# A projection's output tiles copied out of PSUM by ScalarE instead of VectorE, in a hybrid decoder layer

## Chip, cores and metric

One core of a Trainium2 chip runs the whole layer as one program. The metric is the device time of one execution in microseconds (us). The kernel before takes 3181.49 us, the median of 3 runs (3175.52 to 3181.75).

## What is computed

One decoder layer on 2048 tokens of width 1024, in float32. Only its first part matters here: a norm, one input projection, and a recurrent group (RG-LRU) that works on the projection's first six tiles.

```python
h = rms_norm(x, norm1_gain) * (1.0 + scale1) + shift1
proj = h @ w_in
(xa, ya, fq, fk, fv, ff, gq, gk, gv, glow, gg) = jnp.split(proj, ...)
xa = causal_depthwise_conv(xa, conv_w, conv_b)
out_a = rg_lru(xa, ...) * jax.nn.gelu(ya)
out_b = forgetting_attention(fq, fk, fv, ff, ...)
out_c = gated_linear_attention(gq, gk, gv, glow, gg, ...)
mix = jnp.concatenate([out_a, out_b, out_c], axis=-1) @ w_out
```

`shift1` and `scale1` are parts of `mod = silu(c) @ w_mod + b_mod`, the modulation. The attention, the second projection and a feed-forward part follow; they are not touched.

## The kernel before

The stage is the function `project_in_and_recur`. The tokens are cut into 4 blocks of 512 (index b). In each block the projection makes 24 tiles of 128 features (index i), called units; unit j = 24 b + i. Units 0 to 2 of a block are xa, 3 to 5 are ya (the recurrent group), and 6 to 23 are the tiles that later stages read from memory. A unit is 24 matmuls into one of 3 PSUM banks (`g_ps`): for each of 8 row tiles three products, since weight and activation are each split into a high and a low half (lines 77 to 79).

Per unit each engine does the following, in the order in which its own loop is written; every engine's queue runs strictly in that order.

- **SP** issues the load of the weights of unit j+2 into one of 2 buffers of `w_raw` (line 153), once GpSimd has written the lower half of the unit that held that buffer. In step 3 of a block it loads the next block's x. In steps 6 to 11 of blocks 0 and 1, and at the start of block 2, it loads a chunk of `w_mod` (1 MB, line 148), once VectorE has worked off the chunk three before (`modacc_ready`). From step 7 on it issues the store of tile i-1 from `stage` (3 buffers, line 158); the store of tile 23 comes in step 0 of the next block.
- **ScalarE** copies the weights of unit j+2 to `w_hi` (`high`, line 239), which rounds them; this needs the load, and the end of unit j-1, whose buffer it takes. Behind it stand, in some steps, the recurrent group's functions: sigmoids of the gates (lines 289, 290) in steps 6, 8 and 10, tanh and exponentials (297, 298) in step 11, roots (251, 307) in step 15, GELUs (311) in step 16; squares of the next block's x (245) in steps 6 to 9, its norm (257) in steps 16 to 19, and stores of the recurrent group's result to `mix` (318) in steps 20 to 22.
- **GpSimd** writes the lower half, `w_lo = w_raw - w_hi` (line 201), into one of 2 buffers; it needs the end of the unit that used that buffer, two before. It also sums the squares (212) and multiplies for the recurrence (228).
- **TensorE** does the unit when `w_lo` is written and the PSUM bank is free, which is when the copy of the unit three before is done (`evicted`). Behind units 4, 6 and 8 stand the gate products (line 508); the product in step 8 needs the sigmoids that ScalarE computes in step 8. Behind some units stand the column sums of a chunk (`mod_ps`, line 474): the chunk that VectorE worked off in step i-2.
- **VectorE** copies each finished unit out of PSUM (`evict`, line 384): xa and ya to their tiles, 6 to 23 to `stage`. Behind the copies stand convolutions (394, 397), the modulation's chunks in steps 5 to 10 (`modulate`, 348, 351; chunk c needs the column sums of chunk c-2, whose buffer it takes), the recurrence (407 to 426) and the next block's norm (356 to 365).

The order on SP in one step, lines 173 to 184, is this:

```python
if j + RAW < N:
    weights(j + RAW)
...
if (b, i - 1) in chunk_at and chunk_at[b, i - 1] + MW < MOD_CHUNKS:
    chunk(chunk_at[b, i - 1] + MW)
if i >= LRU_UNITS + 1:
    store(b, i - 1)
```

Of the kernel before, what the change touches and what calls it, by code (L numbers as in the profile page):

```python
# [81 lines left out]
def project_in_and_recur(nc, vec, mod, xT, w_mod, w_in, w_gates, consts, vec_in, proj, mix):  # L82
# [18 lines left out]
    with ExitStack() as ctx:  # L101
# [4 lines left out]
        def sem(n):  # L106
            sems.append(ctx.enter_context(nc.semaphore(n)))
            return sems[-1]
# [25 lines left out]
        x_in, sq_ready, ssum_ready, norm_sum, rms_ready, rstd_ready = sem("x_in"), sem("sq_ready"), sem("ssum_ready"), sem("norm_sum"), sem("rms_ready"), sem("rstd_ready")  # L134
        xs_ready, h_hi_ready, h_ready = sem("xs_ready"), sem("h_hi_ready"), sem("h_ready")
        w_sem, hi_ready, lo_ready, unit_done, evicted, stored = many("w_in", RAW), sem("hi_ready"), sem("lo_ready"), sem("unit_done"), sem("evicted"), many("stored", STAGES)
        link, sp_act, rate_ready = sem("lru_link"), sem("lru_sp_act"), sem("rate_ready")
        tap_done, conv_ready, halo, gates_done, sig_done, u_ready = sem("lru_tap_done"), sem("lru_conv_ready"), sem("lru_halo"), sem("lru_gates_done"), sem("lru_sig_done"), sem("lru_u_ready")
        tanh_done, decay_done, gelu_done, inv_link, arg_ready, root_done = sem("lru_tanh_done"), sem("lru_decay_done"), sem("lru_gelu_done"), sem("lru_inv_link"), sem("lru_arg_ready"), sem("lru_root_done")
# [2 lines left out]
        with nc.Block() as block:  # L142
            @block.sync
            def _(sp):
                def chunk(c):
                    if c >= MW:
                        sp.wait_ge(modacc_ready, c - MW + 1)
                    sp.dma_start(mod_w[:, c % MW], w_mod[c]).then_inc(modw_in[c % MW], 16)

                def weights(j):  # L150
                    if j >= RAW:
                        sp.wait_ge(lo_ready, j - RAW + 1)
                    sp.dma_start(w_raw[:, j % RAW], w_in[j % N_PROJ]).then_inc(w_sem[j % RAW], 16)

                def store(b, i):
                    q = OUT_UNITS * b + i - LRU_UNITS
                    sp.wait_ge(evicted, N_PROJ * b + i + 1)
                    sp.dma_start(proj[i, :, cols(b)], stage[:, q % STAGES]).then_inc(stored[q % STAGES], 16)

                sp.dma_start(vec[:], vec_in).then_inc(params_in, 16)  # L160
                for c in range(2):
                    chunk(c)
                sp.dma_start(mean_ones[:], consts[:, C_MEAN * P:(C_MEAN + 1) * P]).then_inc(params_in, 16)
                for c in range(2, FIRST_CHUNKS):
                    chunk(c)
                for j in range(RAW):
                    weights(j)
                for t in range(LRU_T):
                    sp.dma_start(gates[:, :, t], w_gates[:, t].rearrange("g p n -> p g n")).then_inc(gates_in, 16)
                for c in range(FIRST_CHUNKS, FIRST_CHUNKS + MW):  # L170
                    chunk(c)
                for b in range(NBLK):
                    for i in range(N_PROJ):
                        j = N_PROJ * b + i
                        if j + RAW < N:
                            weights(j + RAW)
                        if i == X_AT and b + 1 < NBLK:
                            sp.wait_ge(h_ready, KD * (b + 1))
                            sp.dma_start(x_blk[:], xT[:, :, cols(b + 1)]).then_inc(x_in, 16)
# [4 lines that stand above are left out]
                        if i == 0 and b >= 1:  # L184
                            store(b - 1, N_PROJ - 1)
                store(NBLK - 1, N_PROJ - 1)
                for s in range(STAGES):
                    sp.wait_ge(stored[s], 16 * NBLK * OUT_UNITS // STAGES)
# [45 lines left out]
            def _(act):  # L234
# [39 lines left out]
                act.wait_ge(mod_ready, 1)  # L274
                for k in range(KD):
                    norm_high(0, k)
                for b in range(NBLK):
                    for i in range(N_PROJ):
                        j = N_PROJ * b + i
                        if j + 2 < N:  # L280
                            high(j + 2)
                        if i - 1 in SIG_AT:
                            t = SIG_AT.index(i - 1)
                            v = LRU_T * b + t
                            act.wait_ge(gates_done, v + 1)
                            if b >= 1:
                                act.wait_ge(out_stored[t], 16 * b)
                                act.wait_ge(scanned, v - LRU_T + 1)
                            nc.scalar.activation(r_gate[:, t], gate_ps[:, 0], ACT.Sigmoid, bias=wcol("b_r", t)).then_inc(sig_done, 1)
                            nc.scalar.activation(u_in[:, t], gate_ps[:, 1], ACT.Sigmoid, bias=wcol("b_i", t)).then_inc(sig_done, 1)  # L290
                        if i - 1 == RATE_AT:
                            act.wait_ge(rate_ready, 2)
                            act.wait_ge(sig_done, 2 * LRU_T * (b + 1))
                            if b >= 1:
                                act.wait_ge(scanned, LRU_T * b)
                            for t in range(LRU_T):
                                nc.scalar.activation(inv[:, t], r_gate[:, t], ACT.Tanh, scale=rate[:, t:t + 1]).then_inc(tanh_done, 1)
                                nc.scalar.activation(decay[:, t], r_gate[:, t], ACT.Exp, scale=neg_rate[:, t:t + 1]).then_inc(decay_done, 1)
                        if b + 1 < NBLK and SUM_AT <= i < SUM_AT + KD // 2:
                            for k in (2 * (i - SUM_AT), 2 * (i - SUM_AT) + 1):  # L300
                                square(b + 1, k)
                        if i - 1 == ROOT_AT:
                            if b + 1 < NBLK:
                                root(b + 1)
                            for t in range(LRU_T):
                                act.wait_ge(arg_ready, LRU_T * b + t + 1)
                                nc.scalar.activation(inv[:, t], inv[:, t], ACT.Sqrt).then_inc(root_done, 1)
                        if i - 1 == GELU_AT:
                            act.wait_ge(evicted, N_PROJ * b + LRU_UNITS)
                            for t in range(LRU_T):  # L310
                                nc.scalar.activation(ya[:, t], ya[:, t], ACT.Gelu_apprx_tanh).then_inc(gelu_done, 1)
                        if b + 1 < NBLK and i - 1 in NORM_AT:
                            for k in (2 * NORM_AT.index(i - 1), 2 * NORM_AT.index(i - 1) + 1):
                                norm_high(b + 1, k)
                        if i - 1 in SCAN_AT:
                            t = SCAN_AT.index(i - 1)
                            act.wait_ge(out_ready, LRU_T * b + t + 1)
                            act.dma_start(mix[t, :, cols(b)], out[:, t]).then_inc(out_stored[t], 16)
                for t in range(LRU_T):
                    act.wait_ge(out_stored[t], 16 * NBLK)  # L320

            @block.vector
            def _(dve):
# [44 lines left out]
                def evict(b, i):  # L368
                    j = N_PROJ * b + i
                    if i < LRU_T:  # L370
                        if b >= 1:
                            dve.wait_ge(halo, LRU_T * (b - 1) + i + 1)
                        dst = xa[:, i, PAD:]
                    elif i < LRU_UNITS:
                        if b >= 1:
                            dve.wait_ge(out_ready, LRU_T * b)
                        dst = ya[:, i - LRU_T]
                    else:
                        q = OUT_UNITS * b + i - LRU_UNITS
                        if q >= STAGES:  # L380
                            dve.wait_ge(stored[q % STAGES], 16 * (q // STAGES))
                        dst = stage[:, q % STAGES]
                    dve.wait_ge(unit_done, j + 1)
                    nc.vector.tensor_copy(dst, g_ps[:, j % GB]).then_inc(evicted, 1)

                def convolve(b, t):
                    v = LRU_T * b + t
                    tap = lambda n: xa[:, t, n:n + BLK]
                    dve.wait_ge(evicted, N_PROJ * b + t + 1)
                    dve.wait_ge(made, 4)  # L390
                    if b >= 1:
                        dve.wait_ge(gates_done, v - LRU_T + 1)
# [49 lines left out]
                    norm_low(0, k)  # L442
                for b in range(NBLK):
                    for i in range(N_PROJ):
                        evict(b, i)
                        if i in CONV_AT:
                            convolve(b, CONV_AT.index(i))
                        if (b, i) in chunk_at:
# [17 lines left out]
            def _(pe):  # L466
# [20 lines left out]
                for b in range(NBLK):  # L487
                    for i in range(N_PROJ):
                        j = N_PROJ * b + i
                        pe.wait_ge(lo_ready, j + 1)  # L490
                        if j >= GB:
                            pe.wait_ge(evicted, j - GB + 1)
                        for k in range(KD):
                            if i == 0:
                                pe.wait_ge(h_ready, KD * b + k + 1)
# [1208 lines left out]
```

## Time and profile before

| | us |
|---|---|
| median of 3 runs | 3181.49 |
| the profiled execution | 3181.72 |
| its span in the profile | 3179.7 |
| TensorE busy, whole span | 2820.6 (89%) |
| VectorE busy, whole span | 1278.7 (40%) |
| ScalarE busy, whole span | 1133.8 (36%) |
| GpSimd busy, whole span | 1125.2 (35%) |

The projection runs from the start to about 651 us; its first matmul starts at 60.78 us. In the profile PE is TensorE, DVE VectorE, ACT ScalarE, POOL GpSimd; SPq and ACTq are DMA issues by SP and ScalarE. A busy matmul engine is not one at its peak, since matmuls overlap and their ends are modelled. All times below are from the span's start.

### The profile page before, as it was taken

What the parts mean: (1) busy time and instruction counts of PE and PEld (TensorE: products, weight loads), DVE (VectorE), ACT (ScalarE), POOL (GpSimd) and SP (SyncE); (2) the same over time, 40 slices, a digit from 0 to 9 for tenths busy, and PEclk for the clock granted to TensorE, in tenths of its full rate; (3) what the DMA queues carried; (4) which work ended last, traced back from release to release, by engine and by line L of the source; (5) the groups of instructions that cost most, each with busy time, mean ns of one, the idle gap of its engine ahead of it and who ended that gap; (6) DMA issues with size and microseconds to landing.
All of it is one profiled execution on the core that took longest, in us unless ns stands there. A gap on an engine that the chain in (4) does not pass through costs nothing.

```text
span 3179.7 us, 32939 instructions
## 1 busy us (share of the span) xinstructions
PE 2820.6 (89%) x12351; PEld 2251.4 (71%) x12351; DVE 1278.7 (40%) x1719; ACT 1133.8 (36%) x1557; POOL 1125.2 (35%) x524
## 2 busy tenths in 40 slices
PE   3898999955697879656789999999999999999999
PEld 2686878832576767435568888888888888888887
DVE  6778786345465756466221124111231112321100
ACT  2233343332376757443332223222232222322221
POOL 2445454400121212200234444444444444444443
PEclk9999999975698989756799999999999999999999
DMA  5555634435311110200333343332433234333332
GB/s 211 195 168 175 177 118 138 142 143 161 80 47 48 47 47 4 120 1 14 135 104 99 94 135 110 125 99 94 136 110 125 96 97 130 114 101 94 98 113 87
DMA packets 99704, 344.30 MB, mean 108 GB/s; under 512 B 11030, under 2 KB 12838, under 8 KB 91698
## 3 DMA queue, kind: packets, MB, share of 16 engines
q1 hardware_dynamic: 94960, 333.79, 33.2%
q10 hardware_dynamic: 4496, 8.39, 0.7%
q8 instruction: 88, 1.44, 0.2%
q14 instruction: 64, 0.52, 0.1%
q0 software_dynamic: 96, 0.15, 0.0%
HBM read 293.96 MB, written 48.33 MB: 108 GB/s over the span
## 4 chain that ended last, share of the span: by engine, by line
PE 51%; DVE 1%; DMA 0%; ACT 0%; POOL 0%; issue 0%; SPq 0%; ACTq 0%; POOLq 0%
PE ff_d_ps L79 7%; PE ff_d_ps L78 7%; PE ff_d_ps L77 7%; PE ff_u_ps L79 5%; PE ff_u_ps L77 5%; PE ff_u_ps L78 5%; PE ff_g_ps L77 5%; PE ff_g_ps L79 5%; PE ff_g_ps L78 5%; DMA ff_w_raw<-in_w_out 0%; DVE ff_silu L1505 0%; DVE ff_h_lo L1510 0%; PE ff_n_ps L1573 0%; DMA ff_w_raw<-in_w_gate_up 0%; DVE ff_rstd L1499 0%; DVE ff_h_lo L1495 0%
## 5 line engine op out<-in xcount | busy, mean ns | idle before, releaser
L1414 POOL TENSOR_TENSOR ff_w_lo<-ff_w_raw,ff_w_hi 128x1024 fp32r<-128x1024 f32 (+1 forms) x272 | 707.0, 2599 | 923.8 <-PE ff_d_ps L79 361.3
L1423 ACT ACTIVATE ff_w_hi<-ff_w_raw 128x1024 fp32r<-128x1024 f32 (+1 forms) x272 | 309.3, 1137 | 1136.5 <-DMA ff_w_raw<-in_w_gate_up 656.2
L201 POOL TENSOR_TENSOR w_lo<-w_raw,w_hi 128x1024 fp32r<-128x1024 f32 x96 | 238.5, 2485 | 286.0 <-PE g_ps L79 201.2
L1525 DVE TENSOR_TENSOR ff_gated<-ff_silu,ff_u_ps 128x512 f32<-128x512 f32 x88 | 60.6, 688 | 677.1 <-PE ff_u_ps L79 669.9
L77 PE MATMUL g_ps<-h_hi,w_hi 128*128 128x512 f32 x768 | 310.1, 404 | 7.7 <-POOL w_lo L201 4.3
L79 PE MATMUL g_ps<-h_hi,w_lo 128*128 128x512 f32 x768 | 301.1, 392 | 0.0
L78 PE MATMUL g_ps<-h_lo,w_hi 128*128 128x512 f32 x768 | 301.1, 392 | 0.0
L77 PE MATMUL ff_g_ps<-ff_h_hi,ff_w_hi 128*128 128x512 f32 x704 | 275.5, 391 | 8.0 <-DVE ff_h_lo L1510 8.0
L77 PE MATMUL ff_d_ps<-ff_a_hi,ff_w_hi 128*128 128x512 f32 x704 | 275.1, 391 | 0.0
L78 PE MATMUL ff_g_ps<-ff_h_lo,ff_w_hi 128*128 128x512 f32 x704 | 274.6, 390 | 0.0
L79 PE MATMUL ff_g_ps<-ff_h_hi,ff_w_lo 128*128 128x512 f32 x704 | 274.4, 390 | 0.0
L79 PE MATMUL ff_d_ps<-ff_a_hi,ff_w_lo 128*128 128x512 f32 x704 | 273.9, 389 | 0.0
L78 PE MATMUL ff_d_ps<-ff_a_lo,ff_w_hi 128*128 128x512 f32 x704 | 273.9, 389 | 0.0
L77 PE MATMUL ff_u_ps<-ff_h_hi,ff_w_hi 128*128 128x512 f32 x704 | 273.9, 389 | 0.0
L78 PE MATMUL ff_u_ps<-ff_h_lo,ff_w_hi 128*128 128x512 f32 x704 | 273.9, 389 | 0.0
L79 PE MATMUL ff_u_ps<-ff_h_hi,ff_w_lo 128*128 128x512 f32 x704 | 273.9, 389 | 0.0
L810 POOL TENSOR_TENSOR fa_p_lo<-fa_probs,fa_p_hi 128x512 fp32r<-128x512 f32 (+3 forms) x78 | 92.9, 1191 | 406.3 <-ACT fa_p_hi L847 406.3
L239 ACT ACTIVATE w_hi<-w_raw 128x1024 fp32r<-128x1024 f32 x96 | 101.8, 1060 | 361.4 <-DMA w_raw<-in_w_in 308.0
L874 DVE TENSOR_REDUCE fa_ch_max<-fa_s_ps 128x1 f32<-128x512 f32 (+2 forms) x262 | 158.9, 607 | 140.8 <-PE fa_s_ps L930 78.5
L77 PEld LDWEIGHTS g_ps<-h_hi,w_hi 128*128 128x128 f32 x768 | 145.6, 190 | 45.9 <-POOL w_lo L201 7.1
L78 PEld LDWEIGHTS g_ps<-h_lo,w_hi 128*128 128x128 f32 x768 | 145.9, 190 | 32.8 <-issue 3.8
L79 PEld LDWEIGHTS g_ps<-h_hi,w_lo 128*128 128x128 f32 x768 | 145.4, 189 | 31.4
(242 smaller groups left out, 5150.8 us busy)
## 6 DMA issues: line engine op xcount, KB each, us to landing
ff_w_raw<-in_w_gate_up SPq DMA_DIRECT2D x176, 512.0 KB, 3.6
w_raw<-in_w_in SPq DMA_DIRECT2D x96, 512.0 KB, 4.2
ff_w_raw<-in_w_down SPq DMA_DIRECT2D x64, 704.0 KB, 4.2
mod_w<-in_w_mod SPq DMA_DIRECT2D x24, 1024.0 KB, 5.7
proj_dram<-stage SPq DMA_DIRECT2D x72, 256.0 KB, 3.2
ff_w_raw<-in_w_out SPq DMA_DIRECT2D x32, 512.0 KB, 3.7
ff_x<-in_xT SPq DMA_DIRECT2D x4, 2048.0 KB, 10.4
out_yT<-ff_gated SPq DMA_DIRECT2D x32, 256.0 KB, 4.8
```

The lines of the kernel that those rows point to most:

```text
L77: nc.tensor.matmul(out, hi, act_hi, start=first, stop=False)
L78: nc.tensor.matmul(out, hi, act_lo, start=False, stop=False)
L79: return nc.tensor.matmul(out, lo, act_hi, start=False, stop=last)
L201: nc.gpsimd.tensor_tensor(w_lo[:, j % LO], w_raw[:, j % RAW], w_hi[:, j % HI].bitcast(F32), ALU.subtract).then_inc(lo_ready, 1)
L239: nc.scalar.activation(w_hi[:, j % HI], w_raw[:, j % RAW], ACT.Copy).then_inc(hi_ready, 1)
L810: nc.gpsimd.tensor_tensor(p_lo[:, m % PB, r * P:BLK], probs[:, m % PB, r * P:BLK], p_hi[:, m % PB, r * P:BLK].bitcast(F32), ALU.subtract). ...
L874: nc.vector.tensor_reduce(ch_max[:, u % 2, i, c:c + 1], s_ps[:, n % SB, 0:w], AX.X, ALU.max).then_inc(max_done, 1)
L1414: nc.gpsimd.tensor_tensor(w_lo[:, j % LO, wide], w_raw[:, j % RAW, wide], w_hi[:, j % HI, wide].bitcast(F32), ALU.subtract).then_inc(lo_re ...
L1423: nc.scalar.activation(w_hi[:, j % HI, wide], w_raw[:, j % RAW, wide], ACT.Copy).then_inc(hi_ready, 1)
L1525: nc.vector.tensor_tensor(gated[:, i % 2], silu[:, i % 2], u_ps[:, n % 2], ALU.mult).then_inc(gated_ready, 1)
```

## The change

The copies of tiles 6 to 23 of each block go from VectorE to ScalarE. ScalarE does the copy of tile i-1 in step i, directly behind `high(j + 2)` and ahead of that step's other functions; tile 23 comes in step 0 of the next block. These copies count on a semaphore of their own, `out_evicted`. Whoever waited for `evicted` on account of such a tile (SP's store, and TensorE for the bank) now waits for the new one.

```diff
+        out_evicted = sem("out_evicted")
+        was_read = lambda j: (evicted, LRU_UNITS * (j // N_PROJ) + j % N_PROJ + 1) if j % N_PROJ < LRU_UNITS else (out_evicted, OUT_UNITS * (j // N_PROJ) + j % N_PROJ - LRU_UNITS + 1)
...
-                    sp.wait_ge(evicted, N_PROJ * b + i + 1)
+                    sp.wait_ge(out_evicted, q + 1)
...
+                def evict_out(b, i):
+                    q = OUT_UNITS * b + i - LRU_UNITS
+                    if q >= STAGES:
+                        act.wait_ge(stored[q % STAGES], 16 * (q // STAGES))
+                    act.wait_ge(unit_done, N_PROJ * b + i + 1)
+                    nc.scalar.activation(stage[:, q % STAGES], g_ps[:, (N_PROJ * b + i) % GB], ACT.Copy).then_inc(out_evicted, 1)
...
                         if j + 2 < N:
                             high(j + 2)
+                        if i > LRU_UNITS:
+                            evict_out(b, i - 1)
+                        if i == 0 and b >= 1:
+                            evict_out(b - 1, N_PROJ - 1)
...
+                evict_out(NBLK - 1, N_PROJ - 1)
...
-                    else:
-                        q = OUT_UNITS * b + i - LRU_UNITS
-                        if q >= STAGES:
-                            dve.wait_ge(stored[q % STAGES], 16 * (q // STAGES))
-                        dst = stage[:, q % STAGES]
...
-                        evict(b, i)
+                        if i < LRU_UNITS:
+                            evict(b, i)
...
-                            pe.wait_ge(evicted, j - GB + 1)
+                            pe.wait_ge(*was_read(j - GB))
```

ScalarE in block 0, steps 6 to 8, before (names: `sq` squares, `lru_r_gate` and `lru_u_in` sigmoids, `w_hi` the weight copy; `unit_done` and `w_in` are the ends of units and of loads):

```order
L245 ACTIVATE sq<-x_blk 128x512 [waits ssum_ready,x_in] x2
L239 ACTIVATE w_hi<-w_raw 128x1024 [waits unit_done,w_in_1]
L245 ACTIVATE sq<-x_blk 128x512 [waits ssum_ready,x_in] x2
L239 ACTIVATE w_hi<-w_raw 128x1024 [waits unit_done,w_in_0]
L289 ACTIVATE lru_r_gate<-gate_ps,vec 128x512 [waits lru_gates_done]
L290 ACTIVATE lru_u_in<-gate_ps,vec 128x512
```

The same place in the changed kernel:

```order
L248 ACTIVATE sq<-x_blk 128x512 [waits ssum_ready,x_in] x2
L242 ACTIVATE w_hi<-w_raw 128x1024 [waits unit_done,w_in_1]
L285 ACTIVATE stage<-g_ps 128x512 [waits unit_done]
L248 ACTIVATE sq<-x_blk 128x512 [waits ssum_ready,x_in] x2
L242 ACTIVATE w_hi<-w_raw 128x1024 [waits unit_done,w_in_0]
L285 ACTIVATE stage<-g_ps 128x512 [waits unit_done]
L303 ACTIVATE lru_r_gate<-gate_ps,vec 128x512 [waits lru_gates_done]
L304 ACTIVATE lru_u_in<-gate_ps,vec 128x512
```

A copy into `stage` stands behind each weight copy, ahead of the squares and the sigmoids.

SP's queue in block 1, steps 3 to 8, before (`x_blk` the next x, `mod_w` a chunk, `proj_dram` a store):

```order
L179 DMA x_blk<-in_xT 128x8x512 [waits h_ready]
L153 DMA w_raw<-in_w_in 128x1024 [waits lo_ready] x3
L148 DMA mod_w<-in_w_mod 128x2048 [waits modacc_ready]
L153 DMA w_raw<-in_w_in 128x1024 [waits lo_ready]
L158 DMA proj_dram<-stage 128x512 [waits evicted]
L153 DMA w_raw<-in_w_in 128x1024 [waits lo_ready]
```

The same place in the changed kernel:

```order
L182 DMA x_blk<-in_xT 128x8x512 [waits h_ready]
L156 DMA w_raw<-in_w_in 128x1024 [waits lo_ready] x3
L151 DMA mod_w<-in_w_mod 128x2048 [waits modacc_ready]
L156 DMA w_raw<-in_w_in 128x1024 [waits lo_ready]
L161 DMA proj_dram<-stage 128x512 [waits out_evicted]
L156 DMA w_raw<-in_w_in 128x1024 [waits lo_ready]
```

Nothing moves on SP; the store waits for the other semaphore.

## Rows read from the trace of the kernel before

**Rows 1.** Windows of blocks 0 and 3; columns: stretch, length, busy per engine (instructions), clock.

```profile
core 0: us, PE busy (x) PEld busy (x) DVE busy (x) ACT busy (x) POOL busy (x), PEclk, DMA share, GB/s
61.00:218.00 157.00, 146.91 (x617) 115.96 (x618) 126.48 (x138) 55.49 (x69) 72.32 (x34) 0.97 0.52 164
...
515.00:651.00 136.00, 135.81 (x588) 110.02 (x586) 60.01 (x61) 38.96 (x44) 59.01 (x26) 1.00 0.41 126
```

**Rows 2.** Timeline of GpSimd; columns: start, duration, engine, line, operation, count [idle before, releaser].

```profile
466.12 2.39 POOL L201 TENSOR_TENSOR w_lo<-w_raw,w_hi 128x1024 fp32r<-128x1024 f32 x1 [3.04 <-PE g_ps L79]
...
607.44 2.41 POOL L201 TENSOR_TENSOR w_lo<-w_raw,w_hi 128x1024 fp32r<-128x1024 f32 x1 [3.04 <-PE g_ps L79]
```

**Rows 3.** Waits between engines, 61 to 651 us; columns: total, times, longest.

```profile
PE gate_ps L508 <- ACT lru_u_in L290: 18.6, 3, 7.7
```

**Rows 4.** Waits of SP's queue, 0 to 660 us.

```profile
SPq L158 <- DVE stage L384: 243.8, 64, 6.9
...
SPq L148 <- DVE mod_acc L351: 152.1, 21, 15.0
```

**Rows 5.** Timeline of SP and VectorE, block 2, stores and weight loads.

```profile
457.20 0.68 DVE L384 COPY stage<-g_ps 128x512 f32<-128x512 f32 x1
...
457.90 0.33 SPq L158 DMA_DIRECT2D proj_dram<-stage  x1
458.27 0.43 SPq L153 DMA_DIRECT2D w_raw<-in_w_in  x1
...
492.50 0.43 SPq L153 DMA_DIRECT2D w_raw<-in_w_in  x1
```

**Rows 6.** Timeline of ScalarE, block 2: the weight copies of those loads.

```profile
462.47 1.06 ACT L239 ACTIVATE w_hi<-w_raw 128x1024 fp32r<-128x1024 f32 x1 [6.52 <-DMA w_raw<-in_w_in]
...
496.51 1.06 ACT L239 ACTIVATE w_hi<-w_raw 128x1024 fp32r<-128x1024 f32 x1 [2.33 <-DMA w_raw<-in_w_in]
```

**Rows 7.** Timeline of SP, ScalarE and TensorE, block 2, units 8 to 12.

```profile
415.97 0.43 SPq L153 DMA_DIRECT2D w_raw<-in_w_in  x1
...
436.88 0.33 SPq L153 DMA_DIRECT2D w_raw<-in_w_in  x1
...
425.40 1.06 ACT L239 ACTIVATE w_hi<-w_raw 128x1024 fp32r<-128x1024 f32 x1
426.37 0.67 ACT L289 ACTIVATE lru_r_gate<-gate_ps,vec 128x512 f32<-128x512 f32 x1
...
427.76 3.19 PE L508 MATMUL gate_ps<-lru_conv,lru_gates 128*128 128x512 f32 x4 [3.87 <-ACT lru_u_in L290]
```

**Rows 8.** Groups by line, 61 to 651 us; columns: count, busy us, mean ns, idle before.

```profile
L290 ACT ACTIVATE lru_u_in<-gate_ps,vec 128x512 f32<-128x512 f32 x12 | 8.1, 679 | 0.0
...
L384 DVE COPY stage<-g_ps 128x512 f32<-128x512 f32 x72 | 49.1, 682 | 83.1 <-PE g_ps L79 83.1
```

**Rows 9.** Timeline of SP and ScalarE, block 2, beside a store to mix.

```profile
508.44 0.46 SPq L153 DMA_DIRECT2D w_raw<-in_w_in  x1
...
513.26 1.06 ACT L239 ACTIVATE w_hi<-w_raw 128x1024 fp32r<-128x1024 f32 x1 [4.28 <-DMA w_raw<-in_w_in]
```

**Rows 10.** Timeline of SP, ScalarE and TensorE, block 0, units 9 and 14.

```profile
110.48 0.43 SPq L153 DMA_DIRECT2D w_raw<-in_w_in  x1
...
116.31 1.06 ACT L239 ACTIVATE w_hi<-w_raw 128x1024 fp32r<-128x1024 f32 x1 [12.08 <-DMA w_raw<-in_w_in]
...
159.09 1.06 ACT L239 ACTIVATE w_hi<-w_raw 128x1024 fp32r<-128x1024 f32 x1 [0.21 <-DMA w_raw<-in_w_in]
...
162.89 0.50 PE L77 MATMUL g_ps<-h_hi,w_hi 128*128 128x512 f32 x1 [0.89 <-POOL w_lo L201]
```

**Rows 11.** Timeline of SP and ScalarE, block 3, units 14 and 15.

```profile
588.12 0.33 SPq L153 DMA_DIRECT2D w_raw<-in_w_in  x1
...
586.79 1.05 ACT L239 ACTIVATE w_hi<-w_raw 128x1024 fp32r<-128x1024 f32 x1
591.80 1.06 ACT L239 ACTIVATE w_hi<-w_raw 128x1024 fp32r<-128x1024 f32 x1 [3.96 <-DMA w_raw<-in_w_in]
```

**Rows 12.** Windows of the attention stage that follows; columns as in Rows 1.

```profile
930.00:940.00 10.00, 7.88 (x39) 5.97 (x40) 8.63 (x13) 6.89 (x16) 3.03 (x3) 1.00 0.07 26
```

More of the change, by code:

```diff
@@ L308, in _ @@
                         if i - 1 == GELU_AT:
-                            act.wait_ge(evicted, N_PROJ * b + LRU_UNITS)
+                            act.wait_ge(evicted, LRU_UNITS * (b + 1))
                             for t in range(LRU_T):
@@ L373, in evict @@
                         dst = xa[:, i, PAD:]
-                    elif i < LRU_UNITS:
+                    else:
                         if b >= 1:
@@ L388, in convolve @@
                     tap = lambda n: xa[:, t, n:n + BLK]
-                    dve.wait_ge(evicted, N_PROJ * b + t + 1)
+                    dve.wait_ge(evicted, LRU_UNITS * b + t + 1)
                     dve.wait_ge(made, 4)
```

## Prediction

> **What bounds the kernel now.** I cut the projection into its four blocks of 24 units. In block 3 TensorE is busy 135.81 of 136.0 us: nothing but its own work sets the end there. In block 0 it is busy 146.91 of 157.0 us [rows 1]. A unit at full rate takes 5.44 us: the lower half of each unit's weights (GpSimd) starts when the unit two before it ends, and in the row at 607.44 it follows 2.40 us of work and 3.04 us of idling [rows 2]. The largest idle piece of TensorE in blocks 0 to 2 is the third gate product, which waits 18.6 us in three places for ScalarE's sigmoids [rows 3]. Those wait behind a weight copy, and that for its load.
>
> So I looked at who holds the loads. SP's queue runs in order, and its waits are: 243.8 us for VectorE's copies into stage (the stores), 152.1 us for VectorE's modulation [rows 4]. A store that waits stands ahead of the next weight load. That is the place where this change acts.
>
> **The loop that the change closes.** Before, store i-1 waited for a VectorE copy that depends only on TensorE's unit. Now it waits for a ScalarE copy, and ScalarE does that behind the weight copy of unit i+2, whose load SP issued just ahead of this store. So load n+1 waits for store, store for ScalarE's copy out of PSUM, that for weight copy n, and that for load n to land. One turn of this loop is:
>
> - load to weight copy: seven quiet loads of block 2, each 0.37 us behind a store, take 4.20, 4.19, 3.94, 4.16, 4.13, 3.85 and 4.01 us, mean 4.07 (first and last in [rows 5] and [rows 6]). I take 4.1.
> - weight copy to the start of ScalarE's next instruction: 0.97 us (425.40 to 426.37) [rows 7].
> - the copy out of PSUM: not in the trace. The nearest rows are ScalarE's sigmoids of the same shape from PSUM, 679 ns, and VectorE's copy of the same tile, 682 ns [rows 8]. I take 0.68. Both ends lie close together.
> - end of the copy to the store, and store to load: 0.02 us (457.20 + 0.68 to 457.90) and 0.37 us [rows 5]. I take 0.4 together.
>
> Sum: 4.1 + 0.97 + 0.68 + 0.4 = **6.15 us a turn, against 5.44 us a unit**. Each unit under the loop loses 0.71 us once the buffers' slack is used up. By the Trainium skill (VectorE: DVE Perf Modes, the section on the TRN2 errata) a ScalarE copy from PSUM to SBUF takes 172 cycles plus one for each element at 1.2 GHz, an estimate of 0.57 us for 512; by that the turn is 6.04 us and the loss of about 31 units under the loop 3.4 us smaller. The trace's 679 ns for a read of the same shape disagrees, and I stay with the row.
>
> The loop holds loads 10 to 27 of a block (27 being unit 3 of the next), since stores stand between the loads there; in units 0 to 6 there is none, and the lead is rebuilt. Three loads of each block fall beside a store of mix: 508.44 to 513.26 is 4.82 us [rows 9], so some 0.6 us more each.
>
> Unit n can start 7.7 us after its load is issued: 4.1 landing, 1.06 weight copy, 2.41 lower half [rows 2, 6], 0.1 for the semaphores.
>
> **What the change removes.** 72 VectorE copies, 682 ns each, 49.1 us of VectorE [rows 8]. TensorE waits for none of them, so I put that at zero by itself. What they could free is the modulation and with it SP's waits for it. But modulation of chunk c waits for the column sums of chunk c-2, which TensorE does after the unit of the same step. The copy that now goes away stood at the same point in time. A chunk can start at most one copy (0.6 us) earlier, and no load stands nearer for it. I take zero; the bound is in the rivals.
>
> **What it adds, by block.** The shifts are against the profiled execution (3181.72 us, span 3179.7; the median of runs is 3181.49, so the two agree).
>
> *Block 0.* At the third gate a copy now lies ahead of the sigmoids: +0.6 us. The load ahead is issued some 3 us later, but there the transfer queue holds a 1 MB chunk in front of it, and it should land about when it did. Near the end of the chunks TensorE has no lead left: in unit 14 it waits 0.89 us for the lower half at 162.89 [rows 10]. Weight copy 14 now starts at about 159.5 instead of 159.09 (the copy of unit 10 stands ahead of the exponentials), load 15 is issued at 159.5 + 0.97 + 0.68 + 0.4 = 161.6, and unit 15 starts at 169.3 instead of 162.89 + 5.44 = 168.3: +1.0. Units 16 to 27 are then bound by the loop: 12 x 0.71 = 8.5. Loads beside mix: 3 x 0.6 = 1.8. Sum **11.3**.
>
> *Block 1* has the same order. The entry may cost anything from 0 to 1.0; I take 0.5. Sum **10.8**.
>
> *Block 2* has a chunk on SP only early. Load 9 is issued at 415.97 and lands in some 5.8 us, as in block 0 (110.48 to 116.31) [rows 7, 10]; then 0.97 + 0.68 + 0.4 puts load 10 at about 423.8, where the old kernel had issued it without waiting, and its weight copy at 427.9 instead of 425.40. With the copy of unit 7 ahead of them the sigmoids end 3.1 later, and TensorE, waiting at 427.76 [rows 7], loses 3.0. From load 12 (436.88 before [rows 7], 437.5 now) three turns lead to load 15 at 456.0, whose lower half is ready at 463.6. TensorE wants it at 466.12 - 0.4 + 3.0 = 468.7 [rows 2]. The lead of 5.1 lasts 7 units, five are bound: 3.5, and 1.8 for mix. Sum **8.3**.
>
> *Block 3.* Weight copy 14 was at 586.79, load 15 at 588.12 [rows 11]. Now the weight copy before it lands 0.4 later and a copy stands behind it: weight copy 14 at 587.8, load 15 at 589.9, lower half ready at 597.5, wanted at 607.44 - 5.44 - 0.4 = 601.6 [rows 2]. The lead of 4.1 lasts to unit 20; 2.2 units' worth is lost by unit 23: 1.6, and 0.6 for one mix. Sum **2.2**.
>
> ScalarE's other work (exponentials, roots, GELUs, the norm) lies within the 4.5 us in which it waits for the next load, except the burst of exponentials, counted above. If that cover goes, each overhang adds to the loop.
>
> Total 11.3 + 10.8 + 8.3 + 2.2 = 32.6. **Forecast: 3181.7 + 32.6 = 3214 us.** The stages behind the projection move by that and change in nothing else. What is late next, in place of the loop, is nothing: TensorE idles some 0.7 us in each turn. I count no loss of clock for that: in a stretch where TensorE was busy 7.88 of 10 us the granted clock stayed 1.00, the 2.4 GHz level [rows 12].
>
> **The rivals.**
>
> *A, a short loop.* If loads land as one does whose store lies further ahead, 588.12 to 591.80 or 3.68 us [rows 11], a turn is 5.73 and loses 0.29: 3.5 + 1.8 in each of blocks 0 and 1 with nothing lost at entry, 3.0 in block 2, none in block 3. 3195 us. Against it: the store still stands 0.37 ahead. Chance 0.08.
>
> *B, a long loop.* If stores, loads and ScalarE's other work push all loads to 4.7, near that beside mix, a turn is 6.75 and loses 1.31: 16.7 and 16.2 in blocks 0 and 1, 3.0 + 8.1 x 1.31 = 13.6 in block 2, 4.9 x 1.31 = 6.4 in block 3, the mix within it. About 53: 3235 us. For it: ScalarE gets busier. Chance 0.12.
>
> *C, hidden.* If a turn is under 5.44, which needs a landing under 3.4 us, only the gates cost: 0.6 + 0.6 + 3.0, 3186 us. No row shows such a landing. Chance 0.04.
>
> *D, faster.* VectorE without its copies modulates earlier, SP's 152.1 us of waits for it shrink [rows 4], the loads of the gate stretch come early, and the 18.6 us at the third gates vanish [rows 3]: 3163 us if nothing of the loop binds. It decides if modulation can run ahead of TensorE by more than one unit. Against it stands its wait for the column sums. The Trainium skill (Perfetto Trace Analysis, Optimizing Scalar/DVE Operations) says that moving work to Scalar may make sense where DVE is saturated. By that rule the time would fall as in this rival; the rows of SP show that what waits here is a queue, not an engine that is full. Chance 0.04.
>
> **How the numbers follow.** The forecast's case has 0.72. Its own spread is that of the landing: 3.9 to 4.3 gives a loss of 0.51 to 0.91 a unit, some 24 to 42 us. With half of A and B the range is 3198 to 3233. About 0.2%, 6.4 us, is what a measurement of this kernel tells from no change: faster 0.04 (D), same 0.04 (C), slower 0.92.
>
> **What would show it.** In the changed kernel's profile: SP's waits for the store name ScalarE's copy into stage; weight loads of units 16 to 27 in blocks 0 and 1 follow each other by 6.15 us; TensorE waits for the lower half there about 0.7 us each unit; the blocks grow by 11, 11, 8 and 2 us. The copy itself takes 0.6 to 0.7 us. It is wrong if the loads still come every 5.44 us, if the modulation starts before the column sums of two chunks back, or if the clock falls in the loop.

## The result, and the profile after

The changed kernel takes 3210.09 us, the median of 4 runs (3206.92 to 3212.94); the kernel before, run beside it, takes 3179.27 (3175.52 to 3181.75). The ratio is 1.0096 with a 95% interval of 1.0080 to 1.0112: slower by about 31 us. The forecast was 3214 us. The profiled execution took 3209.05 us, its span 3207.1, which is 27.4 more than before.

**Where the time went.** The third copy of ya, at the end of unit 5, can be told apart in every block. Here it is on VectorE's timeline, with TensorE's last matmul of the projection (columns as in [rows 2]), in the kernel before:

```profile
99.49 0.69 DVE L384 COPY lru_ya<-g_ps 128x512 f32<-128x512 f32 x1 [1.86 <-PE g_ps L79]
252.15 0.69 DVE L384 COPY lru_ya<-g_ps 128x512 f32<-128x512 f32 x1 [1.93 <-PE g_ps L79]
405.06 0.69 DVE L384 COPY lru_ya<-g_ps 128x512 f32<-128x512 f32 x1 [1.93 <-PE g_ps L79]
549.45 0.69 DVE L384 COPY lru_ya<-g_ps 128x512 f32<-128x512 f32 x1 [1.93 <-PE g_ps L79]
...
650.42 0.39 PE L79 MATMUL g_ps<-h_hi,w_lo 128*128 128x512 f32 x1
```

and in the changed kernel:

```profile
98.85 0.69 DVE L394 COPY lru_ya<-g_ps 128x512 f32<-128x512 f32 x1 [1.87 <-PE g_ps L79]
261.60 0.69 DVE L394 COPY lru_ya<-g_ps 128x512 f32<-128x512 f32 x1 [1.91 <-PE g_ps L79]
426.04 0.69 DVE L394 COPY lru_ya<-g_ps 128x512 f32<-128x512 f32 x1 [1.47 <-PE g_ps L79]
577.18 0.69 DVE L394 COPY lru_ya<-g_ps 128x512 f32<-128x512 f32 x1 [1.94 <-PE g_ps L79]
...
678.56 0.39 PE L79 MATMUL g_ps<-h_hi,w_lo 128*128 128x512 f32 x1
```

From mark to mark the changed kernel takes 10.1, 11.5, 6.8 and 0.4 us longer (162.75, 164.44, 151.14 and 101.38 against 152.66, 152.91, 144.39 and 100.97). Together that is 28.8; since the first mark lies 0.6 earlier, the projection ends 28.1 us later, and that is the whole difference of the spans, within 0.7.

**The loop.** What SP's queue waits for, 0 to 690 us (columns as in [rows 4]):

```profile
SPq L161 <- ACT stage L285: 363.2, 69, 8.5
SPq L151 <- DVE mod_acc L366: 127.9, 19, 15.0
SPq L156 <- POOL w_lo L204: 106.0, 25, 15.0
```

The store, which waited for VectorE for 243.8 us [rows 4], now waits for ScalarE's copy for 363.2. SP's timeline in block 0, and ScalarE's beside it:

```profile
161.06 0.33 SPq L161 DMA_DIRECT2D proj_dram<-stage  x1
161.43 0.43 SPq L156 DMA_DIRECT2D w_raw<-in_w_in  x1
166.82 0.33 SPq L161 DMA_DIRECT2D proj_dram<-stage  x1
167.19 0.43 SPq L156 DMA_DIRECT2D w_raw<-in_w_in  x1
172.63 0.33 SPq L161 DMA_DIRECT2D proj_dram<-stage  x1
173.00 0.43 SPq L156 DMA_DIRECT2D w_raw<-in_w_in  x1
178.91 0.33 SPq L161 DMA_DIRECT2D proj_dram<-stage  x1
179.28 0.44 SPq L156 DMA_DIRECT2D w_raw<-in_w_in  x1
```

```profile
165.25 1.06 ACT L242 ACTIVATE w_hi<-w_raw 128x1024 fp32r<-128x1024 f32 x1 [4.22 <-DMA w_raw<-in_w_in]
166.22 0.58 ACT L285 ACTIVATE stage<-g_ps 128x512 f32<-128x512 f32 x1
...
177.34 1.06 ACT L242 ACTIVATE w_hi<-w_raw 128x1024 fp32r<-128x1024 f32 x1 [4.74 <-DMA w_raw<-in_w_in]
178.31 0.58 ACT L285 ACTIVATE stage<-g_ps 128x512 f32<-128x512 f32 x1
```

One turn can be read off: load 161.43, weight copy 165.25 (3.82), copy 166.22 (0.97), store 166.82 (0.60), next load 167.19 (0.37): 5.76 us. The third turn shown takes 6.28, since its load landed in 4.34. From unit 16 to unit 25 of block 0 the weight copies come 6.30 us apart on average (6.41 and 6.24 in blocks 1 and 2); before, 5.66 in block 0. Of these nine turns the six away from a store of mix take 5.74 to 6.75 us, 6.13 on average, with landings of 4.19 on average; the three beside one take 6.65.

**What waits.** Waits between engines, 61 to 680 us:

```profile
POOL w_lo L204 <- ACT w_hi L242: 192.7, 49, 10.6
POOL w_lo L204 <- PE g_ps L79: 108.5, 33, 17.7
...
PE gate_ps L519 <- ACT lru_u_in L304: 21.2, 3, 7.7
DVE mod_acc L363 <- PE mod_ps L485: 18.6, 5, 8.9
PE g_ps L77 <- POOL w_lo L204: 18.1, 20, 2.4
```

GpSimd no longer mostly waits for TensorE's buffer, as in [rows 2], but for the weights; TensorE waits 20 times for a lower half; and the modulation waits for the column sums. The third gate's wait, 18.6 before [rows 3], is 21.2.

**The copy.** Group by line (columns as in [rows 8]):

```profile
L285 ACT ACTIVATE stage<-g_ps 128x512 f32<-128x512 f32 x72 | 41.6, 580 | 6.8 <-PE g_ps L79 6.8
```

**TensorE's time and the clock.** The matmuls of the first of a unit's three products (columns as in [rows 8], over the whole span) and the window of the projection (columns as in [rows 1]), in the kernel before:

```profile
L77 PE MATMUL g_ps<-h_hi,w_hi 128*128 128x512 f32 x768 | 310.1, 404 | 7.7 <-POOL w_lo L201 4.3 <-DVE h_lo L365 3.3
61.00:651.00 590.00, 566.43 (x2422) 454.26 (x2422) 418.78 (x432) 197.71 (x239) 278.68 (x130) 0.98 0.50 155
```

and in the changed one:

```profile
L77 PE MATMUL g_ps<-h_hi,w_hi 128*128 128x512 f32 x768 | 314.9, 410 | 21.8 <-POOL w_lo L204 18.1 <-DVE h_lo L380 3.5
61.00:679.00 618.00, 577.89 (x2421) 455.39 (x2420) 351.64 (x360) 230.28 (x310) 274.56 (x130) 0.97 0.47 147
```

Of the 28.1 us, 13.8 are longer waits for lower halves (18.1 against 4.3) and 2.6 longer waits at the gates; but 11.5 are busy time, for the same matmuls (577.89 against 566.43). From mark to mark TensorE is busy 5.7, 4.3, 1.8 and 0.3 us longer, and the mean granted clock goes from 0.97, 0.97, 0.99 and 1.00 to 0.95, 0.96, 0.98 and 1.00. Windows of the changed kernel show one source of that:

```profile
61.00:229.80 168.80, 154.35 (x628) 119.68 (x628) 112.00 (x119) 63.10 (x86) 71.11 (x35) 0.95 0.47 153
...
157.00:163.00 6.00, 6.00 (x20) 4.75 (x20) 5.96 (x3) 4.03 (x7) 2.38 (x1) 0.72 0.41 126
...
219.00:223.00 4.00, 3.77 (x10) 2.95 (x11) 0.00 (x0) 1.54 (x2) 0.84 (x2) 0.57 0.48 180
...
383.00:387.00 4.00, 4.00 (x12) 3.17 (x11) 0.00 (x0) 1.54 (x2) 0.92 (x1) 0.57 0.41 145
...
550.50:678.50 128.00, 126.51 (x544) 101.65 (x543) 42.73 (x42) 46.39 (x60) 56.06 (x25) 1.00 0.43 130
```

In the three short stretches the mean granted clock is 0.72, 0.57 and 0.57 with TensorE busy throughout or nearly so, so a good part of each lies at the 1.2 GHz level. Each lies behind a wait of TensorE for a lower half: 2.19 us that end at 156.49, 1.83 at 219.23 and 1.83 at 382.60. In the kernel before the clock is 1.00 from 155 to 213, 215 to 229 and 317 to 403 us. Block 3, at 1.00, is nearly as full as before (126.51 of 128.0 us against 135.81 of 136.0 [rows 1]).

### The profile page after: what moved, and what is told of

It reads as the page before. It is cut to its first block, busy times and chain, and to the rows that moved or that the text cites. A ratio compares the mean times of both kernels' runs of the same rounds, so it can differ in the third digit from the quotient of the medians.

```text
span 3207.1 us, 32940 instructions
## 1 busy us (share of the span) xinstructions
PE 2827.8 (88%) x12351; PEld 2248.9 (70%) x12351; DVE 1207.7 (38%) x1647; ACT 1168.0 (36%) x1629; POOL 1121.5 (35%) x524
## 4 chain that ended last, share of the span: by engine, by line
PE 50%; DVE 1%; DMA 0%; ACT 0%; POOL 0%; issue 0%; SPq 0%; ACTq 0%; POOLq 0%
PE ff_d_ps L77 7%; PE ff_d_ps L78 7%; PE ff_d_ps L79 7%; PE ff_u_ps L78 5%; PE ff_u_ps L79 5%; PE ff_u_ps L77 5%; PE ff_g_ps L78 5%; PE ff_g_ps L79 5%; PE ff_g_ps L77 5%; DMA ff_w_raw<-in_w_out 0%; DVE ff_silu L1516 0%; DVE ff_h_lo L1521 0%; PE ff_n_ps L1584 0%; DMA ff_w_raw<-in_w_gate_up 0%; DVE ff_rstd L1510 0%; DVE ff_h_lo L1506 0%
## 5 line engine op out<-in xcount | busy, mean ns | idle before, releaser
L77 PE MATMUL g_ps<-h_hi,w_hi 128*128 128x512 f32 x768 | 314.9, 410 | 21.8 <-POOL w_lo L204 18.1
```

Of the source, the lines that this page charges most:

```text
L77: nc.tensor.matmul(out, hi, act_hi, start=first, stop=False)
```

## The experiments

All runs stand beside the kernel before, whose median in the four sessions was 3180.4 to 3183.2 us.

**e1: ScalarE's copy ahead of its weight copy.**

```diff
-                        if j + 2 < N:
-                            high(j + 2)
                         if i > LRU_UNITS:
                             evict_out(b, i - 1)
...
+                        if j + 2 < N:
+                            high(j + 2)
```

> ScalarE does the copy of tile i-1 ahead of the weight copy of unit j+2, not behind it. The work on each engine stays that of the changed kernel; only the store no longer depends on the newest load. Theory (a loop through SP's queue: store waits for copy, copy for weight copy, weight copy for the load just issued): the loop is open, weight loads of units 16 to 27 follow each other by 5.44 us again, and the time falls back to 3178 to 3185 us (some 0.5 us stay at each third gate and at the exponentials). Rival 1 (the copies themselves lie on the path of the weight copies, 72 x 0.48 us = 35 us of ScalarE): each copy now delays its weight copy even more, so 3210 us or above.

3183.55 us, ratio 1.0011 (1.0001 to 1.0020). The same copies by the same engine, one place further up, give back nearly all (waits of SP and of TensorE):

```profile
SPq L161 <- ACT stage L285: 221.0, 64, 10.0
PE g_ps L77 <- POOL w_lo L204: 4.5, 2, 2.3
```

**e2: the store one step later, the copies as in the change.**

```diff
-                        if i >= LRU_UNITS + 1:
-                            store(b, i - 1)
+                        if i >= LRU_UNITS + 2:
+                            store(b, i - 2)
```

> As the changed kernel, but SP issues the store of tile i-2 in step i, one step later than before; ScalarE's order is that of the changed kernel. Theory: the store then waits for a copy that stands behind the weight copy before, whose load is a step older; a turn of the loop covers two units, about 6.2 us against 10.9, and binds nowhere: 3178 to 3186 us. Rival 1 (the copies on ScalarE cost by their own length): 3210 us, as ScalarE's queue is unchanged.

3184.05 us, ratio 1.0008 (0.9998 to 1.0018); SP waits 62.4 us for copies. Opening the loop on SP does the same as opening it on ScalarE.

**e3: each tile copied twice**, first into a tile that nobody reads, so the loop is one copy longer.

```diff
+                    act.wait_ge(pad_done, q)
+                    nc.scalar.activation(pad[:], g_ps[:, (N_PROJ * b + i) % GB], ACT.Copy).then_inc(pad_done, 1)
```

> As the changed kernel, but ScalarE copies each of the 72 tiles twice, first into a pad. Theory: a turn of the loop grows by the start-to-start distance of two copies, 0.48 us, from about 6.2 to 6.7; units 15 to 27 of blocks 0 and 1 lose 12 x 0.48 = 5.8 us each more, blocks 2 and 3 reach the loop earlier (some 5 and 4 more), the gates 0.5 each: about 20 us more than the changed kernel, 3226 to 3234 us. Rival 1: all 72 copies count, 35 us more, 3245 us. Rival 2 (what costs is TensorE's or GpSimd's memory traffic beside VectorE, not a queue): no further change, 3210 us.

3238.73 us, ratio 1.0179 (1.0163 to 1.0196), between the two expectations. The two copies start 0.48 us apart, and the weight copies of units 16 to 25 come 6.86 us apart in block 0, against 6.30. Waits, 61 to 690 us:

```profile
PE g_ps L77 <- POOL w_lo L205: 34.1, 36, 2.5
PE gate_ps L522 <- ACT lru_u_in L307: 23.8, 3, 8.3
```

Taken from mark to mark as above, the blocks take 9.3, 5.3, 6.6 and 5.4 us longer than in the changed kernel. My sum fell short of that, most in block 0, where I had 5.8 and some 0.5 at the gate; why is not shown. Block 3, whose lead covers nearly all of the loop of the changed kernel, no longer covers this one.

**e5: the loop without new work.** The kernel before, where the store also waits until ScalarE has copied the weights of unit i+3.

```diff
+                    sp.wait_ge(hi_ready, min(N_PROJ * b + i + 4, N))
                     sp.wait_ge(evicted, N_PROJ * b + i + 1)
```

> The kernel before, VectorE still makes all copies, with one wait more: SyncE's store of tile i also waits until ScalarE has copied the weights of unit i+3. That closes the loop of the change (load, weight copy, store, next load) without any new work on ScalarE. Loop theory: a turn is the landing 4.1, the weight copy 1.06 and the store's issue 0.4, so 5.55 us against the 5.3 to 5.44 us that TensorE needs for a unit: 0.1 to 0.25 a unit over some 14 units of three blocks, and 0.6 for each of 9 loads beside the stores of mix, so 3185 to 3196 us, and SyncE's store waits name ScalarE's weight copy. Rival 1 (the 42 us of new work on ScalarE is what costs, whatever queue it is behind): within 2 us of the kernel before, 3178 to 3183.

3187.97 us, ratio 1.0018 (1.0008 to 1.0028), in the range of the loop theory, and nothing on ScalarE was added. The weight copies of units 16 to 25 come 5.78 us apart in block 0. SP's waits, 0 to 690 us:

```profile
SPq L158 <- DVE stage L385: 187.3, 51, 6.2
SPq L148 <- DVE mod_acc L352: 144.3, 21, 15.0
SPq L159 <- ACT w_hi L240: 129.3, 51, 7.7
```

The store waits for the weight copy, as the theory has it, but the price is small: TensorE waits 5.7 us for lower halves, and the projection ends 3.0 us later than before, no more than in e1 and e4 (2.9 and 3.6), where the loop is open. So e5 shows a loop that hardly costs, not a price of its own. With turns of 6.30 (the change) and 6.86 us (e3) the projection ends 28.1 and 54.4 us later: the price grows with the loop's length.

**e12: the stores on ScalarE's queue**, right behind the copies, everything else as in the change.

```diff
+                    act.wait_ge(out_evicted, q + 1)
+                    act.dma_start(proj[i, :, cols(b)], stage[:, q % STAGES]).then_inc(stored[q % STAGES], 16)
```

> The changed kernel with the stores of tiles 6 to 23 issued by ScalarE itself, directly behind its copy, and no store on SyncE's queue. The order of weight copies and copies on ScalarE stays as in the change, and the chunks of the modulation stay where they are. Loop theory: what closes the loop is that loads and stores share one queue in order; with the stores on another queue SyncE's loads wait for buffers and chunks only, TensorE's waits for lower halves fall from 18.1 us to under 6, and the time is 3178 to 3188. Rival 1 (ScalarE's new work and its place behind the weight copy cost, whatever issues the store): 3205 to 3225, with some 0.4 us more on ScalarE for each store.

3180.23 us, ratio 0.9991 (0.9982 to 1.0001). The wait of TensorE:

```profile
PE g_ps L77 <- POOL w_lo L199: 4.7, 4, 1.4
```

So the loss needs the loads and the stores on one queue, in this order. The Trainium skill (Perfetto Trace Analysis, DMA Optimizations) says that it may make sense, above all with loops or control flow in a program, to give inputs and outputs an engine each for issuing; this run agrees, worth 30 us here.

**e4: VectorE's relief alone.** Tiles 6 to 23 are copied by no engine; SP stores a zeroed stage once TensorE has done the unit, so these outputs are left out.

```diff
-                    sp.wait_ge(out_evicted, q + 1)
+                    sp.wait_ge(filled, 1)
+                    sp.wait_ge(unit_done, N_PROJ * b + i + 1)
```

> Left out: tiles 6 to 23 are copied by no engine; SP stores a zeroed stage when the unit is done. VectorE is relieved as in the changed kernel, ScalarE gets nothing. This is the price of VectorE's relief alone. Theory: modulation still waits for TensorE's column sums, so the relief is worth little: 3173 to 3181 us. Rival (VectorE's copies held the modulation, and that SP): the waits at the third gates, 18.6 us in the kernel before, largely vanish: 3160 to 3166 us.

3182.9 us, ratio 1.0011 (1.0001 to 1.0020), 2 us over the range of my theory. Without its 49 us of copies VectorE gains nothing: SP still waits for the modulation, and TensorE waits 20.3 us at the third gates.

```profile
SPq L152 <- DVE mod_acc L364: 138.7, 21, 15.0
```

That line is the next suspect: the chunk's DMA, which waits for VectorE ahead of a load.

**e6: SP's queue loosened in the kernel before.** Store as in e2, and the chunk:

```diff
-                        if (b, i - 1) in chunk_at and chunk_at[b, i - 1] + MW < MOD_CHUNKS:
-                            chunk(chunk_at[b, i - 1] + MW)
+                        if (b, i - 2) in chunk_at and chunk_at[b, i - 2] + MW < MOD_CHUNKS:
+                            chunk(chunk_at[b, i - 2] + MW)
```

> The kernel before, with SyncE's queue loosened alone: it issues a chunk of the modulation and a store of a tile each one step later than before (behind one more load of weights). No copy moves. Theory: the three waits of TensorE for the third gate's input (18.6 us) are due to weight loads that SyncE holds behind VectorE's modulation; with chunk and store a step later each load is out some 5 us sooner there, the three waits fall to 6 to 13 us, and the time is 3168 to 3176. Rival 3 (those waits are due to VectorE's or ScalarE's own work, not to the held loads): 3179 to 3184.

3167.68 us, ratio 0.9954 (0.9939 to 0.9969): faster than the kernel before. Waits of TensorE, 61 to 690 us:

```profile
PE mod_ps L475 <- DVE mod_acc L352: 6.5, 6, 1.7
PE gate_ps L509 <- ACT lru_u_in L291: 4.1, 3, 2.5
```

The 18.6 us of [rows 3] are 4.1, less than I had expected to be left. Now TensorE waits for column sums, and VectorE's timeline shows why (126 to 136 us, the wait behind it on TensorE):

```profile
126.84 0.68 DVE L385 COPY stage<-g_ps 128x512 f32<-128x512 f32 x1
127.44 0.77 DVE L349 TENSOR_SCALAR mod_acc<-mod_w,c_act 128x256 f32<-128x256 f32 x1
128.25 6.54 DVE L352 SCALAR_TENSOR_TENSOR mod_acc<-mod_w,c_act,mod_acc 128x256 f32<-128x256 f32 x7
134.70 0.69 DVE L385 COPY stage<-g_ps 128x512 f32<-128x512 f32 x1
```

```profile
134.84 0.61 PE L475 MATMUL mod_ps<-ones_col,mod_acc 128*128 128x1 f32 x4 [1.70 <-DVE mod_acc L352]
```

VectorE works there without a gap, and the copies to `stage` lie between the chunks.

**e7: both, with ScalarE's copies.** e1 and the chunk of e6.

> The changed kernel with ScalarE's copy of tile i-1 ahead of its weight copy, and SyncE's chunks of the modulation one step later: no load of weights stands directly behind VectorE any more. It asks whether VectorE's relief is worth something once no other wait hides it. Rival 4 (the relief was worth something and the chunks in SyncE's queue hid it): the waits for the third gate fall to 3 to 9 us and the time is 3162 to 3172, at least 3 us under e6. Theory (the relief is worth nothing: VectorE's modulation waits for the column sums of the chunk two before, not for VectorE's time): no more than 2 us under e6.

3160.38 us, ratio 0.9938 (0.9921 to 0.9954): **faster than both kernels**, by 22 us (0.6%) and 50 us. The waits for column sums are gone from TensorE's list; the third gates wait 7.0 us. By the medians it is 7.3 us under e6, where my theory had 2 at most; it is also 1.6 below the range of rival 4, and the intervals of e6 and e7 overlap. The projection ended at 637.9 us in e6 and at 630.6 here.

**e8: e2 and the chunk of e6, on the changed kernel.**

> The changed kernel, ScalarE's copy behind its weight copy as in the change, and SyncE's stores and chunks each one step later, as in e6. Loop theory: the store no longer waits for the copy that waits for the load just ahead of it, so the loop stays open as in e2, and the chunk is out of the way of the loads: as e6 within 3 us. Rival 1 (ScalarE's order is what costs): 3195 to 3210.

3162.64 us, ratio 0.9939 (0.9922 to 0.9956): far from rival 1, but 5.0 us under e6, where the theory had 3 at most.

**e9: the changed kernel with the chunk of e6 alone.**

> The changed kernel as it is (copy behind the weight copy, store right behind), with SyncE's chunks of the modulation alone one step later. Loop theory: the loop stays closed in each block's last units, so SyncE's store waits still name ScalarE's copy with over 250 us and TensorE still waits for lower halves (12 us or more); only the waits for the third gate fall (21.2 to 5 to 10), and with them a part of the lead changes: 3186 to 3197 us. Rival 5 (the chunk behind VectorE was what closed the loop, the copy's place was not): within 4 us of e7, 3157 to 3165.

3189.93 us, ratio 1.0031 (1.0018 to 1.0044). SP's queue and TensorE, waits of 61 to 690 us:

```profile
SPq L161 <- ACT stage L285: 331.3, 66, 8.6
```

```profile
PE g_ps L77 <- POOL w_lo L204: 12.8, 17, 1.9
PE gate_ps L519 <- ACT lru_u_in L304: 7.8, 3, 2.7
```

The gates are mended, the loop is not. It is the chunk that mends them: e2, where the store alone goes later, leaves 18.1 us there. By the projection's ends the two effects add: the loop costs 25.2 us with the chunk at its old place (e1 against the change) and 25.3 with the chunk later (e7 against e9).

**e10: e4 with the chunk of e6**; tiles 6 to 23 are left out as in e4.

> As e4 (tiles 6 to 23 are copied out of PSUM by no engine; SyncE stores a zeroed stage when TensorE has done the unit), with SyncE's chunks one step later: VectorE's relief alone, with loads no longer directly behind VectorE. Relief theory after e7 (VectorE runs without a gap from unit 5 to 10, so each of six copies that it loses lets the modulation end some 0.6 us earlier, worth about 2.4 us a block in three blocks, seen as TensorE's waits for the column sums): 3157 to 3164, as e7 and at least 3 us under e6's 3167.7. Rival 6 (e7's gain over e6 is not VectorE's relief but the earlier store): 3165 to 3172.

3163.94 us, ratio 0.9945 (0.9928 to 0.9962); the projection ended at 634.7 us. That lies at the upper end of the relief theory's range, 1 us under rival 6's, and does not decide between them.

**e11: e7 and e8 together.**

> e7 and e8 together: ScalarE's copy ahead of its weight copy, SyncE's chunks and stores each one step later. If the loop and the hold by VectorE are each already open by one of these edits, opening them twice gives nothing more: 3156 to 3165 us, within 3 us of e7 and of e8. If a store right behind its copy still held loads in e7: 3150 to 3156.

3163.14 us, ratio 0.9943 (0.9926 to 0.9959): nothing more to be had.

In e7, e8, e10 and e11, where VectorE makes no copies, the projection ended 3 to 7 us sooner than in e6, and TensorE waited at most 3.6 us for column sums, against 6.5 in e6. The intervals of their ratios overlap that of e6, so by the times alone this last gain is not settled.

## Why the prediction was right, and where it was not

**The loop: right.** SP's store waits name ScalarE's copy, the loads of a block's last units come by its turn, TensorE waits for lower halves. e1, e2 and e12 each open the loop at another place and each takes the loss back; e3 lengthens it and the loss grows. e5 closes a shorter one without the copy, at a price too small to tell.

**The copy's size: wrong.** I put 0.68 us, from reads of the same shape; it took 0.58. The Trainium skill (VectorE: DVE Perf Modes, the section on the TRN2 errata) had led to an estimate of 0.57, with which this trace agrees. The rows that I trusted are another function of ScalarE, which also reads `vec`, and another engine.

**The landing: nearly right, and the turn right by luck.** I had 4.1 us; the six quiet turns of block 0 have 4.19 on average, from 3.80 to 4.81. The copy was 0.10 too long and the landing 0.09 too short, so the quiet turn came out at 6.13 against 6.15, and with the loads beside mix at 6.30 against 6.35 (6.15 plus three loads of nine with 0.6 each).

**The blocks.** Forecast 11.3, 10.8, 8.3 and 2.2; measured, each shifted by some units since the marks stand at unit 5, 10.1, 11.5, 6.8 and 0.4. The sum of 32.6 is 4.5 over the 28.1 of the trace; 0.6 of that is the earlier first mark. In blocks 0 to 2 the differences go the way of the turns, 6.30, 6.41 and 6.24 against 6.35. Two terms were too large: the lead of block 3 (weight copies came 5.91 us apart at its end, not 6.15, so it lasted; 1.8), and the third gate of block 2, which waits 6.21 us instead of 3.87 [rows 7], a loss of 2.3 where I had 3.0. At the gates of blocks 0 and 1 I named +0.6 each, which the sums do not add (1.0 + 8.5 + 1.8 are the 11.3); they changed by -0.5 (7.26 after) and +0.7 (7.72).

**VectorE's relief at zero: right for this kernel, for half of the reason.** e4 shows it. The modulation does wait for the column sums (18.6 us after, no such wait before). But e7, e8, e10 and e11 suggest that the chunk's place in SP's queue hid a gain as well, of 3 to 7 us by the projection's ends; the times do not settle it. Rival D had the right mechanism, early loads that end the gates' waits; the change does not set it going, an edit of SP's order does (e6).

**No loss of clock: wrong.** I named a fall of the clock in the loop as a sign against me and took TensorE's loss to be idle time alone, some 0.7 us in each unit under the loop. Between the marks of block 0 TensorE waits for lower halves in six places only, 6.7 us in all, and is busy 5.7 us longer. The clock fell in three stretches where the kernel before was at 1.00: 6 us at 0.72 and twice 4 us at 0.57, so 6 x 0.28 + 2 x 4 x 0.43 = 5.1 us of work at most, of the 11.5 us that TensorE is busy longer. How much of it moved the end stays open: a unit that runs longer finds its successor's weights sooner, and no run changed the clock alone. That the time still came out near the forecast fits a loop that sets the pace whatever TensorE does within a turn, but this is argued and not shown.

## What to carry to other kernels

Before a copy is given to another engine, look at what stands ahead of it there and at who issues DMAs behind its result: here an eviction behind a load's consumer, and a store ahead of the next load, made a round trip of landing, two ScalarE instructions and two issues that every unit had to pay. Compare the turn of such a loop with the time of a unit; here 6.30 us against 5.44 cost 25 us, and moving one instruction by one place, or the stores to another queue, avoids it. An engine's relief may be hidden by a queue that waits for something else, so try it together with the edit that frees the queue.

## What the runs showed of the hardware that was not expected

ScalarE copies a 128x512 tile out of PSUM in 580 ns, where its sigmoid on the same shape, which also reads `vec`, takes 679 and VectorE's copy 682 [rows 8]; two such copies in a row start 0.48 us apart (e3). And waits of TensorE of about two microseconds (2.19, 1.83 and 1.83) in otherwise full stretches were followed by some microseconds in good part at the 1.2 GHz level, at 157, 219 and 383 us of the changed kernel.
